# A two-block model forward pass: the skip term of the long convolution taken out of the filter and added after the inverse transform

**Trace summary.** How to read it: one execution, slowest core, us unless ns; L and a number is a source line. 1 busy time by engine, 2 the same in 40 slices (tenths; PEclk the granted TensorE clock), 3 DMA queues, 4 the chain that set the end, 5 groups by cost and what they waited for, 6 DMA issues and landing times.

```text
span 4520.1 us, 49629 instructions
## 1 busy us (share of the span) xinstructions
PE 4200.6 (93%) x19244; PEld 2992.2 (66%) x19244; DVE 1872.7 (41%) x2157; ACT 1230.9 (27%) x1869; POOL 1373.5 (30%) x968
## 2 busy tenths in 40 slices
PE   7999998899999999757999999998999989999997
PEld 3644775345666665356888888886666668888886
DVE  2252662304566664474154304324444455323322
ACT  3111331202222221212143223224454444223222
POOL 2110000000000002871244444443444444444443
PEclk8999999999999999978999999999999999999998
DMA  5110003300000001342122232232000022323332
GB/s 208 47 33 24 0 0 141 117 30 20 24 20 24 20 14 66 66 87 65 51 93 94 96 102 93 97 102 85 24 24 24 21 83 93 97 97 99 97 98 102
DMA packets 107395, 303.05 MB, mean 67 GB/s; under 512 B 16868, under 2 KB 34559, under 8 KB 106928
## 3 DMA queue, kind: packets, MB, share of 16 engines
q1 hardware_dynamic: 94752, 264.14, 18.7%
q0 software_dynamic: 5024, 22.63, 1.3%
q10 hardware_dynamic: 7472, 14.22, 0.8%
HBM read 277.62 MB, written 20.97 MB: 66 GB/s over the span
## 4 chain that ended last, share of the span: by engine, by line
PE 63%; issue 17%; POOL 11%; DVE 6%; ACT 2%; DMA 1%; POOLq 0%; ACTq 0%; SPq 0%; DVEq 0%
PE banks L270 21%; PE banks L284 17%; PE banks L2665 6%; POOL w_parts L255 6%; PE banks L1318 4%; PE banks L823 3%; PE banks L1345 2%; PE banks L2739 2%; DVE neg_max L902 2%; PE banks L2768 1%; PE banks L2755 1%; PE banks L1299 1%; PE banks L640 1%; DMA w_ring<-in_weights 1%; PE banks L1144 1%
## 5 line engine op out<-in xcount | busy, mean ns | idle before, releaser
L255 POOL TENSOR_TENSOR w_parts<-w_ring,w_parts 128x1024 fp32r<-128x1024 f32 x344 | 835.3, 2429 | 1130.4 <-ACT w_parts L248 1130.4
L270 PE MATMUL banks<-x_high,w_parts 128*128 128x512 f32 x2944 | 912.8, 390 | 0.0
L284 PE MATMUL banks<-hidden,w_ring 128*128 128x512 f32 x1728 | 772.9, 602 | 36.0 <-DMA w_ring<-in_weights 19.3
L248 ACT ACTIVATE w_parts<-w_ring 128x1024 fp32r<-128x1024 f32 x344 | 364.5, 1060 | 1292.4 <-PE banks L270 1285.0
L270 PEld LDWEIGHTS banks<-x_high,w_parts 128*128 128x128 f32 x2944 | 552.9, 188 | 117.5 <-issue 2.2
L284 PEld LDWEIGHTS banks<-hidden,w_ring 128*128 128x128 f32 x1728 | 326.4, 192 | 447.7 <-issue 426.2
L270 PE MATMUL banks<-x_low,w_parts 128*128 128x512 f32 x1472 | 573.0, 389 | 0.0
L270 PE MATMUL banks<-hidden_high,w_parts 128*128 128x512 f32 x1600 | 482.2, 391 | 6.0 <-POOL w_parts L255 6.0
L270 PEld LDWEIGHTS banks<-hidden_high,w_parts 128*128 128x128 f32 x1600 | 301.7, 189 | 71.0 <-POOL w_parts L255 6.8
L2873 DVE TENSOR_TENSOR_SCAN arena<-arena,flags 128x128 f32<-128x128 f32 (+3 forms) x192 | 229.5, 1199 | 286.6 <-ACT arena L2814 285.2
L270 PEld LDWEIGHTS banks<-x_low,w_parts 128*128 128x128 f32 x1472 | 276.4, 188 | 58.8 <-issue 1.9
(11 more groups left out here) (387 smaller groups left out, 5441.1 us busy)
## 6 DMA issues: line engine op xcount, KB each, us to landing
w_ring<-in_weights SPq DMA_DIRECT2D x460, 512.0 KB, 3.4
resid<-in_xT ACTq DMA_DIRECT2D x2, 2048.0 KB, 25.7
arena<-in_fn_seq POOLq DMA_DIRECT2D x1, 4096.0 KB, 16.7
resid_spill<-resid POOLq DMA_DIRECT2D x1, 4096.0 KB, 12.3
hidden<-resid_spill POOLq DMA_DIRECT2D x1, 4096.0 KB, 13.9
s_in<-hidden SPq DMA_DIRECT2D x4, 1024.0 KB, 9.1
hidden<-s_in SPq DMA_DIRECT2D x32, 128.0 KB, 5.9
hidden<-s_out SPq DMA_DIRECT2D x4, 1024.0 KB, 5.0
```

The costliest lines, as they stand in the source:

```text
L248: nc.scalar.activation(WP[:, g % 2, 0, :], WR[:, (g % RING) * TILE:(g % RING + 1) * TILE], ACT.Identity).then_inc(w_hi, 1)
L255: nc.gpsimd.tensor_tensor(WP[:, g % 2, 1, :], WR[:, (g % RING) * TILE:(g % RING + 1) * TILE], WP[:, g % 2, 0, :].bitcast(F32), ALU.subtrac ...
L270: mm = nc.tensor.matmul(PS[:, bank + h // H, :], w[a][:, k % KB, :], srcs[b][:, k, at + h:at + h + H], start=(first and i + q == 0), stop= ...
L284: mm = nc.tensor.matmul(PS[:, b + h // H, 0:w], W[:, s, k, :], src[:, k, h:h + w], start=(k == 0), stop=(k == KB - 1))
```

**Old kernel.**

| what | value |
|---|---|
| time, median of 3 runs | 4522.27 us (4522.13 to 4523.01) |
| the profiled execution's own time | 4522.27 us |
| its span in the trace | 4520.1 us |
| TensorE matmuls (PE) busy | 4200.6 us, 93% |
| VectorE (DVE) busy | 1872.7 us, 41% |
| GpSimd (POOL) busy | 1373.5 us, 30% |
| ScalarE (ACT) busy | 1230.9 us, 27% |

**Task.**

```python
HY_WIDTH, HY_ORDER, L = 768, 2, 1024

def hyena_filters(...):                        # k: the filter taps of both orders, 2L long
    ...
    h = h * decay[:, None, None, :]
    h = h / (jnp.sum(jnp.abs(h), axis=(0, 2), keepdims=True) + EPS)
    zero = jnp.zeros((1, HY_ORDER, HY_WIDTH), f32)
    return jnp.concatenate([h[:, :, 0], zero, h[:0:-1, :, 1]], axis=0)

def fft_long_conv(z, kfull):
    L = z.shape[1]
    zf = jnp.fft.rfft(z, n=2 * L, axis=1)
    kf = jnp.fft.rfft(kfull, n=2 * L, axis=0)
    return jnp.fft.irfft(zf * kf[None], n=2 * L, axis=1)[:, :L]

def hyena_mixer(u, conv_w, conv_b, w1, b1, w2, b2, w3, freq, skip):
    L = u.shape[1]
    uc = short_conv3(u, conv_w, conv_b)
    v, x1, x2 = jnp.split(uc, HY_ORDER + 1, axis=-1)
    k = hyena_filters(L, w1, b1, w2, b2, w3, freq)
    z = v.astype(jnp.float32)
    for o, gate_o in enumerate((x1, x2)):
        z = gate_o.astype(jnp.float32) * (fft_long_conv(z, k[:, o]) + skip[o].astype(jnp.float32) * z)
    return z.astype(u.dtype)
```

**Change tried.** The skip no longer enters the filter: `scale` loses its two small VectorE operations and its wait for the rows. GpSimd multiplies the signal z in place by the skip, 128 x 2048 elements a pass, once TensorE has read z in all four z units (`sp_t` at 10 n + 10). In `gated` VectorE adds this product in each of four blocks, 128 x 512 elements, before the gate. VectorE takes all four z units before the first half of the spectrum. In the filter units the even one comes first, and the load of the next rows waits for GpSimd's product.

```diff
--- before.py
+++ after.py
@@ -1193,7 +1193,7 @@
     g_h, g_dec, g_g, g_abs, g_acc, g_pm, g_sum, g_inv = (sem("g_" + x) for x in (
         "h", "dec", "g", "abs", "acc", "pm", "sum", "inv"))
     sp_t, sp_c, sp_d, z_d = (sem("fft_" + x) for x in ("t", "c", "d", "zd"))
-    i_t, z_new = sem("inv_t"), sem("z_new")
+    i_t, i_skip, z_new = sem("inv_t"), sem("inv_skip"), sem("z_new")
     UC, SP_ = ar(B_UC, T), ar(B_UC + T, T + 2)
     HALF = [ar(B_T1 + i * H, H) for i in range(2)]
     DEC = [ar(B_T1 + i * 256, 256) for i in range(2)]
@@ -1234,7 +1234,7 @@
     FWD.update({("odd", b, ty): 4 + 2 * b + ty for b in range(2) for ty in range(2)})
     INV = {("even", 0, 0): 8, ("even", 0, 1): 9, ("even", 1, 0): 2, ("even", 1, 1): 3}
     INV.update({("odd", b, ty): 10 + 2 * b + ty for b in range(2) for ty in range(2)})
-    K_UNITS = [(mb, kind) for mb in range(2) for kind in ("sum", "diff", "even")]
+    K_UNITS = [(mb, kind) for mb in range(2) for kind in ("even", "sum", "diff")]
     Z_UNITS = [(mb, kind) for mb in range(2) for kind in ("even", "odd")]
 
     class Hyena(Stage):
@@ -1253,7 +1253,7 @@
             def rows(c):
                 if c:
                     g.wait_ge(g_dec, 16 * c)
-                    g.wait_ge(g_inv, 2 * c)
+                    g.wait_ge(i_skip, 2 * c)
                 g.dma_start(SQ[:, 0:768], ins["hy_rows"][c]).then_inc(rows_in, 16)
 
             def add_abs(n):
@@ -1269,6 +1269,11 @@
             for n in range(6):
                 if n < 5:
                     w3(n + 1)
+                g.wait_ge(sp_t, 10 * n + 10)
+                g.wait_ge(rows_in, 16 * (n // 2 + 1))
+                z = role("v", n // 2)
+                nc.gpsimd.tensor_tensor(z, z, SKIP[n % 2].unsqueeze(1).broadcast_to([P, 8, 256]),
+                                        ALU.mult).then_inc(i_skip, 1)
                 if n % 2 and n < 5:
                     rows(n // 2 + 1)
                 if n < 5:
@@ -1540,12 +1545,7 @@
             def scale(n):
 
                 v.wait_ge(g_sum, n + 1)
-                v.wait_ge(rows_in, 16 * (n // 2 + 1))
                 link(ts(INVN, PS[:, 6, 0:256], 1e-6, float(T), ALU.add, ALU.mult))
-                at_zero, skip = PM[0:1, 0, 0, :], ACC[0:1, 0:256]
-                link(stt(skip, INVN[0:1, :], 1.0 / T, SKIP[n % 2][0:1, :], ALU.mult, ALU.mult))
-                v.wait_ge(g_pm, 8 * (n + 1))
-                tt(at_zero, at_zero, skip, ALU.add)
                 nc.vector.reciprocal(INVN, INVN).then_inc(g_inv, 1)
 
             def two(s):
@@ -1602,11 +1602,13 @@
 
                 c, o = n // 2, n % 2
                 z, x = role("v", c), role(("x1", "x2")[o], c)
+                v.wait_ge(i_skip, n + 1)
                 for b in range(4):
                     v.wait_ge(i_t, 4 * n + b + 1)
                     t, zb = ZT[b % 2], z[:, 2 * b:2 * b + 2, :]
                     link(tt(t, PS[:, 4 + b, :].rearrange("p (b c) -> p b c", b=2),
                             INVN.unsqueeze(1).broadcast_to([P, 2, 256]), ALU.mult))
+                    link(tt(t, t, zb, ALU.add))
                     tt(zb, t, x[:, 2 * b:2 * b + 2, :], ALU.mult).then_inc(z_new, 1)
 
             def back(c, i):
@@ -1635,13 +1637,13 @@
             conv(x1)
             for n in range(6):
                 at = tiles_at(n)
-                for mb in range(2):
-                    for u in (2 * mb, 2 * mb + 1):
-                        z_unit(n, u)
-                    v.wait_ge(sp_d, 10 * n + 8 + 2 * mb)
-                    if mb and n < 5:
-                        conv(at[0])
-                    spectrum(n, mb)
+                for u in range(4):
+                    z_unit(n, u)
+                v.wait_ge(sp_d, 10 * n + 10)
+                spectrum(n, 0)
+                if n < 5:
+                    conv(at[0])
+                spectrum(n, 1)
                 if n < 5:
                     conv(at[1])
                 gated(n)
```

**Effect.** Change in run time: +1.1%.

The changed kernel takes 4569.5 us (4567.9 to 4571.1) against 4522.2 us before: a ratio of 1.0106, 95% interval 1.0091 to 1.0122, so 47.3 us slower.

What follows compares the result with a forecast made beforehand. TensorE was taken to bound the Hyena stage. Waits of 30 us plus 8.5 in pass 5 less 2 gave 36.5, with some clock loss about 40: 4561 us forecast, range 4538 to 4575.

Steps and rivals of the forecast that it cites:

- VectorE's order: Passes 0 to 4: spectrum begins about 1.9 us after the last z unit's end, making TensorE wait 3 us.
- The product against VectorE: Hyena stage: GpSimd's product, some 4.9 us, holds the spectrum still until about 5 us after the z units.
- The wait per pass: Before the first inverse in passes 0 to 4: TensorE waits 6 us each, 30 us in all.
- Pass 5: Second inverse starts 7 us later, and four added operations put about 1.5 us on the tail: 8.5 us.
- The clock: Inverses behind new waits: if a slower clock follows there too, up to 1.9 us on top of each.
- The forecast without GpSimd's blocking: Whole kernel, if GpSimd's product did not hold VectorE up: about 4541 us.
- The gain of the shorter scaling: Two small VectorE operations removed from each scaling, mostly beside filter matmuls: about 2 us saved in all.
- The 24 additions in the gating: Added VectorE work in the gating; the prediction counted only pass 5's four, about 1.5 us on its tail.

**Why the prediction came true, and which term was too small.**

The main cause: with the change the first half of the spectrum on VectorE ends 4.6 to 5.5 us later than the projection tile with which TensorE covers that time. Before, all that the inverse waits for was done 1.2 to 2.3 us ahead of the tile's end. The new waits before the first inverse are 26.6 us in passes 0 to 4, and the inverses behind them run 12.0 us longer at a lower clock. In pass 5 another 8.7 us come. Two parts share this. VectorE takes all four z units before the spectrum, and GpSimd's product of signal and skip runs just as the spectrum starts and holds VectorE up. With the order put back alone the kernel took 4546.1 us, with the product moved behind the spectrum alone 4548.1 us, with both 4520.8 us, which can't be told from the 4522.7 us of before. So the 47.3 us hang on these two, up to the few us that this comparison leaves open, and in about equal parts: 21 us go when the product alone is moved, 23 us when the order alone is put back.

- **VectorE's order.** The prediction said that the spectrum would start 1.9 us after TensorE's z units and that this alone made a wait of 3 us under a tile of 13.7 us. With the product moved away the spectrum started 2.1 us after the z units and the wait was 3.05 us in passes 1 to 4 and 2.09 us in pass 0. This step held.
- **The product against VectorE.** The prediction took VectorE to stand still until the product ended, from a row of the feed-forward stage where 128x512 operations beside GpSimd's work took 2320 ns in the mean (691 to 2756) instead of 690 ns. In the changed kernel the first operation of the spectrum took 3.16 us instead of 0.69 and ended 0.5 us behind the product. This held as well. The Trainium skill says the same (SBUF — State Buffer, "Who interferes with whom"): "A DVE instruction with two SBUF inputs contends with a GpSimd instruction that reads SBUF". It calls the shared ports an exclusive lock and says that the issue order decides who blocks. The trace agrees: the product was issued first, at 1383.06, and VectorE's operation at 1384.96 stood until it had ended. It agrees also on the exception that the Trainium skill makes for at most one SBUF input: the last z unit's two operations, with one input in PSUM, took 0.69 and 0.68 us in the middle of the same product.
- **The wait per pass, predicted 6 us, was 5.5 us.** The product took 4.52 us, not the 4.9 us scaled from a 2429 ns operation of half its width, which is most of the difference. The Trainium skill (GPSIMD Engine Reference, "3. Performance versus the Vector engine") gives 4497 ns for a measured float32 `tensor_tensor` addition of 2048 elements. The trace's mean of 4516 ns, for a multiplication of 128x2048, agrees. Over passes 0 to 4 the waits were 26.6 us where 30 were said.
- **Pass 5, predicted 8.5 us, was 8.7 us**: 6.9 us on the start of the second inverse and 1.8 us behind it, of which the longer wait for the gating is 1.6.
- **The clock: the term that was mis-sized.** The prediction let up to 1.9 us follow each new wait, but put only about 3.5 us of it into its sum of 40. In the trace the first inverses of passes 0 to 4 ran 12.0 us longer, 1.5 to 3.1 us each, after 4.6 to 5.5 us in which TensorE had idled. The granted clock over their first 5 us was 0.50 (1.2 GHz throughout) in three passes and 0.68 and 0.71 on average in the other two, against 1.00 (2.4 GHz) before. The 1.9 us came from one inverse of before, 8.93 us long; the new ones took 8.60 to 10.19 us. So the term was too small twice: most of it was left out of the sum, and even five times 1.9 us would have been 9.5. With six matmuls that compute nothing of use put into each wait (five in the first pass), the clock stayed at 1.00, each first inverse took 7.17 us, and the kernel took 4555.5 us, 14.0 us less, of which these inverses are 12.0. The forecast without GpSimd's blocking, about 4541 us, was too low mainly for the same reason: with the product moved away the kernel took 4548.1 us, and its first inverses of passes 0 to 4 ran 8.6 us longer than before. So 47 us came out where 39 were forecast, inside the range. That the miss was no larger is in part luck, as the 3.4 us too much in the waits made up for some of the clock.
- **The gain of the shorter scaling, predicted 2 us, was smaller.** TensorE's wait for it at the filter units of pass 0 fell by 0.7 us. Waits at the z units fell by 1.2 us more, but the same 1.2 us came back just ahead of them, where a transpose's wait for VectorE's short convolution rose from 0.9 to 2.1 us in total. Elsewhere TensorE was not waiting for the scaling.
- **The 24 additions in the gating**, 16.6 us of VectorE work, lie on no wait of TensorE's but the last: with order and product put right, they and everything else in the change left the time where it was.

**What to carry to other kernels.**

Before work moves to an idle engine, see which operations of the other engines it will run beside, and how much time those have to spare. Here 27.1 us of GpSimd time, on an engine that was 30% busy, landed on the one stretch where VectorE was 1.2 to 2.3 us ahead of TensorE, and VectorE's new order had used up that lead as well. In VectorE's old order, the same product started 33.5 us behind the z units of pass 2 instead of 0.25, once both spectrum halves were done, and it cost nothing that could be measured. And where a wait of TensorE appears or goes, count the clock with it: in this kernel 26.6 us of new waits brought 12.0 us of slower matmuls behind them.

**What the runs showed of the hardware.**

- The block between VectorE and GpSimd costs GpSimd too. With VectorE's old order the product was issued while a VectorE operation was running, and it took 4.92 to 5.52 us instead of 4.52. In pass 2, where it took 4.92, the next VectorE operation, of 1.22 us, then took 5.42 us. The product still ran for 4.33 us when that operation came, and the operation lost 4.20 us of them.
- The clock's fall after a short wait is not the same each time. In the two kernels with only one part of the change put right, the waits before a first inverse were 2.0 to 3.1 us. Behind waits of 2.33 and 3.05 us the inverse took 7.14 and 7.17 us in one pass each. In the other passes it took 8.79 to 10.22 us behind waits of 1.98 to 3.05 us. Behind the waits of 5.5 us in the changed kernel it was slow every time.
